# Modulation products in four column groups of TensorE, and linear attention's scores in 32x32 diagonal blocks, in a two-block transformer

**Trace summary.** The page is one execution under the profiler, slowest core; times in us unless marked ns, Lnnn a source line. Parts: engine busy times, 40 slices in busy tenths (PEclk is TensorE's granted clock), DMA queues, the critical chain, the costliest instruction groups (busy, mean ns, idle before and its releaser), DMA issues.

```text
span 2762.3 us, 32433 instructions
## 1 busy us (share of the span) xinstructions
PE 2515.9 (91%) x12361; PEld 2014.9 (73%) x12361; DVE 2080.6 (75%) x2252; ACT 1462.3 (53%) x1534; POOL 18.0 (1%) x29
## 2 busy tenths in 40 slices
PE   7998799977876999999999999999888999978998
PEld 3646577766455888888888888876777887868787
DVE  7886886676775898989898998996766554875554
ACT  2413333433143777777777777764545444544543
POOL 0000000000100000000000000000000000000000
PEclk9997899999887999999999999999999999988999
DMA  8461257743142999999999999995213553503452
GB/s 285 142 191 40 98 206 275 251 157 122 63 153 74 370 354 361 349 355 362 356 361 375 361 361 359 354 345 170 89 47 107 179 187 102 183 1 107 138 183 92
DMA packets 274342, 598.12 MB, mean 217 GB/s; under 512 B 28721, under 2 KB 37247, under 8 KB 273025
## 3 DMA queue, kind: packets, MB, share of 16 engines
q1 hardware_dynamic: 252144, 580.30, 59.1%
q10 hardware_dynamic: 22034, 15.67, 2.0%
HBM read 594.87 MB, written 1.06 MB: 216 GB/s over the span
## 4 chain that ended last, share of the span: by engine, by line
PE 68%; DVE 24%; ACT 4%; issue 2%; DMA 1%; ACTq 1%; DVEq 0%; POOLq 0%
PE PS L215 65%; DVE WL L171 5%; PE PS L237 3%; DVE AR L171 2%; ACT WH L207 2%; DVE MOD L171 2%; DVE WF L171 1%; DVE MW L171 1%; DVE HF L171 1%; DVE H L171 1%; DVE SMALL L182 1%; DVE HTR L171 1%; DVE X L171 1%; DVE H L176 1%; ACT AR L207 1%
## 5 line engine op out<-in xcount | busy, mean ns | idle before, releaser
L171 DVE TENSOR_TENSOR WL<-RG,WH 128x1024 fp32r<-128x1024 f32 (+1 forms) x558 | 919.4, 1648 | 359.6 <-ACT WH L207 325.8
L207 ACT ACTIVATE WH<-RG 128x1024 fp32r<-128x1024 f32 (+1 forms) x558 | 781.8, 1401 | 615.8 <-PE PS L215 562.5
L215 PE MATMUL PS<-WH,HTR 128*128 128x512 f32 (+2 forms) x2856 | 834.3, 390 | 40.5 <-DVE HTR L171 14.2
L215 PEld LDWEIGHTS PS<-WH,HTR 128*128 128x128 f32 x2856 | 538.7, 190 | 153.7 <-DVE HTR L171 15.6
L215 PE MATMUL PS<-WL,HTR 128*128 128x512 f32 (+2 forms) x1428 | 497.1, 387 | 1.0 <-DVE WL L171 0.9
L215 PE MATMUL PS<-WH,ATR 128*128 128x512 f32 x1624 | 455.5, 392 | 17.8 <-DVE WL L171 9.8
L215 PEld LDWEIGHTS PS<-WH,ATR 128*128 128x128 f32 x1624 | 304.7, 189 | 82.3 <-DVE WL L171 16.3
L215 PE MATMUL PS<-MW,HTR 128*128 128x512 f32 x1332 | 330.1, 395 | 1.2 <-DVE MW L171 0.7
L215 PEld LDWEIGHTS PS<-WL,HTR 128*128 128x128 f32 x1428 | 271.5, 190 | 54.8 <-DVE WL L171 2.0
L215 PEld LDWEIGHTS PS<-MW,HTR 128*128 128x128 f32 x1332 | 244.5, 188 | 55.6 <-DVE MW L171 6.8
L171 DVE TENSOR_TENSOR MW<-RG,MW 128x2048 fp32r<-128x2048 f32 x112 | 256.8, 2293 | 12.0 <-DVE ATR L171 0.5
(11 more groups left out here) (230 smaller groups left out, 2013.6 us busy)
## 6 DMA issues: line engine op xcount, KB each, us to landing
RG<-in_moe_w_gate SPq DMA_DIRECT2D x112, 1024.0 KB, 5.7
RG<-in_moe_w_up SPq DMA_DIRECT2D x112, 1024.0 KB, 6.0
RG<-in_moe_w_down SPq DMA_DIRECT2D x112, 1024.0 KB, 6.2
RG<-in_w_ff SPq DMA_DIRECT2D x64, 1024.0 KB, 5.1
RG<-in_mod_w SPq DMA_DIRECT2D x48, 1024.0 KB, 5.2
RG<-in_w_in SPq DMA_DIRECT2D x34, 1024.0 KB, 5.9
RG<-in_w_out SPq DMA_DIRECT2D x16, 1024.0 KB, 5.1
RG<-in_ffn_w_gate SPq DMA_DIRECT2D x14, 1024.0 KB, 5.2
```

What stands on the lines that cost most here:

```text
L171: return self.did(lambda: self.e.tensor_tensor(o, a, b, op))
L207: return self.did(lambda: self.e.activation(o, a, f, bias=bias, scale=scale))
L215: return self.did(lambda: self.e.matmul(o, l, r, start=start, stop=stop))
```

**Timings so far.**

| | before |
|---|---|
| median of 3 runs | 2761.65 us |
| lowest, highest | 2755.59, 2763.31 us |
| span of the profiled execution | 2762.3 us |
| TensorE busy in the profiled execution | 2515.9 us (91%) |
| TensorE weight loads (overlap the matmuls) | 2014.9 us (73%) |
| VectorE busy | 2080.6 us (75%) |
| ScalarE busy | 1462.3 us (53%) |
| GpSimd busy | 18.0 us (1%) |
| TensorE's share of the chain that ended last | 68% |
| VectorE's share of that chain | 24% |

**Task.**

```python
c_act = jax.nn.silu(c)                                   # 1 x 1024
for layer in range(DEPTH):                               # 2
    mod = c_act @ mod_w[layer] + mod_b[layer]            # 1024 x 6144 weights a layer
    sh_m, sc_m, gt_m, sh_f, sc_f, gt_f = jnp.split(mod[:, None, :], N_MOD, axis=-1)
    h = x * (1 + sc_m) + sh_m
    u, q, k, v, g_out, a_low = jnp.split(h @ w_in[layer], IN_SPLITS, axis=-1)
    y_s5 = _s5_group(u, ...)
    y_gla = _gla_group(q, k, v, g_out, a_low, ...)
    y = jnp.concatenate([y_s5, y_gla], axis=-1) @ w_out[layer]
    x = _layer_norm(DN_ALPHA * x + (1 + gt_m) * y, ...)
    h = x * (1 + sc_f) + sh_f
    f = _swiglu(h, ...) if layer % 2 == 0 else _moe_swiglu(h, ...)
    x = _layer_norm(DN_ALPHA * x + (1 + gt_f) * f, ...)

# linear attention, for each chunk of 64 tokens and each of 4 heads (keys of 64, values of 128)
o_inter = jnp.einsum('bhik,bhkv->bhiv', q_c * jnp.exp(b_c), state)
diff = b_c[:, :, :, None, :] - b_c[:, :, None, :, :]
decay = jnp.exp(jnp.where(causal[:, :, None], diff, -jnp.inf))
scores = jnp.einsum('bhik,bhjk,bhijk->bhij', q_c, k_c, decay)
o_intra = jnp.einsum('bhij,bhjv->bhiv', scores, v_c)
k_dec = k_c * jnp.exp(b_last - b_c)
new_state = jnp.exp(b_last[:, :, 0, :])[..., None] * state + jnp.einsum('bhjk,bhjv->bhkv', k_dec, v_c)
```

**Change tried.** All six modulation products (three groups of 4 x 512 columns a layer) go to TensorE. Rows of 128 inputs k = 0 to 3 of a load go each to one column group of the array, that is to PSUM partitions 32k to 32k+3; the four partial rows are copied to SBUF together and summed by a further matmul against a selector (K_SEL, SELB), which also lays them out in columns or broadcasts them for the gates. The modulation of layer 1 moves from VectorE in the feed-forward (removed there) into `mixers0` (columns 0 to 2047) and `mixers1` (gates and columns 3072 to 5119).

In linear attention each level is computed only in the 32x32 blocks on the diagonal (level 0: the block to its right, of the odd 32 queries against the even 32 keys), so that the two halves of the sequence of all seven levels of one head take 448 columns of one PSUM bank. A head's mask and sum are one product, one reduction and one combination instead of two products and a reduction for each half. The parts of the output that come from the states are computed ahead of the scores' part, in the same PSUM bank. The orders of `start`, `mixers0` and `mixers1` are new.

```diff
     j, i = np.meshgrid(r, r, indexing="ij")
-    for lev in range(NLEV):
+    jb, ib = np.meshgrid(r % 32, np.arange(32), indexing="ij")
+    c[:, K_MASK:K_MASK + 32] = r[:, None] // 32 % 2 == 0
+    for lev in range(1, NLEV):
         s = 32 >> lev
-        m = (j // (2 * s) == i // (2 * s)) & (j // s % 2 == 0) & (i // s % 2 == 1)
-        c[:, K_MASK + lev * 128:K_MASK + (lev + 1) * 128] = m
-    c[:, K_MASK + 6 * 128:K_MASK + 7 * 128] = j == i
+        m = (jb // (2 * s) == ib // (2 * s)) & (jb // s % 2 == 0) & (ib // s % 2 == 1)
+        c[:, K_MASK + lev * 32:K_MASK + (lev + 1) * 32] = m
+    c[:, K_MASK + 6 * 32:K_MASK + 7 * 32] = jb == ib
...
-    ("mixers0", "v"): "bsgmgggmsgsgsssbggmggsggbgggggggmgsbgbgmggsggggggggmgsggggssggsgggggg",
-    ("mixers1", "a"): "sgmssggggbbsggggggssggggggggssgmsg",
...
 
-        SUMS = ((0, 2048),), ((2048, 1024), (5120, 1024))
-
-        def plan_sums(i):
-
-            for k in (i % 4 * 2, i % 4 * 2 + 1):
-                row = w["mod_w"][1, k * 128:(k + 1) * 128, :].rearrange("p (a n) -> p a n", a=2)
-                src = (row[:, 0:1, 0:2048], row[:, :, 2048:3072])[i // 4]
-                m = len(SUMS[i // 4])
-                W.plan(("sums", i, k), src, m, 2048 // m, raw=W.raw_added)
-
-
-        SUMS_BY = (), (0,), (1, 2), (3,), (4, 5), (6,), (7,)
+        GATES = (4, 5, 10, 11),
+        MODS = (0, (0, 1, 2, 3)), (0, GATES[0]), (0, (6, 7, 8, 9)), (1, (0, 1, 2, 3)), (1, GATES[0]), (1, (6, 7, 8, 9))
...
 
-        MODS = (0, 0, 4), (0, 4, 1), (0, 5, 1), (0, 6, 4), (0, 10, 1), (0, 11, 1), (1, 6, 4)
-
         def pe_mod(pe, i):
-            l, n0, m = MODS[i]
+            l, ns = MODS[i]
             pe.wait_ge(silu_v, 0, "c")
-            for n in range(n0, n0 + m):
+            for m, n in enumerate(ns):
                 for ld in W.of["mod", l, n]:
                     yield
-                    if n == n0 and ld.g == 0:
-                        pe.wait_ge(mod_v, i)
+                    if m == 0 and ld.g == 0:
+                        pe.wait_ge(mod_v, 0, "clear" if i == 0 else f"done{i - 1}")
                     pe.wait_ge(W.landed[ld.slot], ld.use)
                     for k in range(4):
-                        c = ld.g + k
-                        if m == 1:
-                            x = pe.mm(PS[:, 3, :], CBC[:, c, :], ld.dst[:, k, :], c == 0, c == 7)
-                        else:
-                            x = pe.mm(PS[0:4, 3, :], CZ[:, c, 3 - n + n0:7 - n + n0], ld.dst[:, k, :],
-                                      n == n0 and c == 0, n == n0 + 3 and c == 7)
+                        x = pe.mm(PS[32 * k:32 * k + 4, 3, :], CZ[:, ld.g + k, 3 - m:7 - m], ld.dst[:, k, :],
+                                  m == 0 and ld.g == 0, m == 3 and ld.g == 4)
                     x.then_inc(W.raw_used)
-            if m == 4:
-                yield
-                pe.wait_ge(mod_a, 0, f"rows{i}")
+            yield
+            pe.wait_ge(mod_a, 0, f"rows{i}")
+            if ns in GATES:
+                for r in range(4):
+                    if r:
+                        yield
+                        pe.wait_ge(mod_v, 0, f"gate{i}{r - 1}")
+                    pe.mm(PS[:, 3, :], SELB[:, r, :], ROW4[:, :], True, True).then_inc(mod_pe, f"gate{i}{r}")
+            else:
                 for j in range(4):
-                    x = pe.tr(PS[:, 3, 4 * j:4 * j + 4], ROW4[0:4, j * 128:j * 128 + 128], KC[0:4, K_ID:K_ID + 4])
+                    x = pe.mm(PS[:, 3, 4 * j:4 * j + 4], ROW4[:, j * 128:j * 128 + 128], KC[:, K_SEL:K_SEL + 4], True, True)
                 x.then_inc(mod_pe, f"columns{i}")
 
         def a_mod(a, i):
-            l, n0, m = MODS[i]
-            a.wait_ge(*W.of["mod", l, n0 + m - 1][1].raw)
-            a.act(ROW4[0:4, :], PS[0:4, 3, :], ACT.Copy).then_inc(mod_a, f"rows{i}")
+            l, ns = MODS[i]
+            a.wait_ge(*W.of["mod", l, ns[3]][1].raw)
+            a.act(ROW4[:, :], PS[:, 3, :], ACT.Copy).then_inc(mod_a, f"rows{i}")
 
         def v_mod(v, i):
-            l, n0, m = MODS[i]
-            if m == 1:
-                dst = (GTM if n0 < 6 else GTF)[:, n0 % 2 * 512:n0 % 2 * 512 + 512]
-                v.wait_ge(*W.of["mod", l, n0][1].raw)
-                v.wait_ge(gate_in, 2)
-                v.stt(dst, PS[:, 3, :], 1.0, dst, ADD, ADD).then_inc(mod_v)
+            l, ns = MODS[i]
+            if ns in GATES:
+                for r in range(4):
+                    yield
+                    dst = (GTM, GTF)[r // 2][:, r % 2 * 512:r % 2 * 512 + 512]
+                    v.wait_ge(mod_pe, 0, f"gate{i}{r}")
+                    v.wait_ge(gate_in, 2 * l + 2)
+                    v.stt(dst, PS[:, 3, :], 1.0, dst, ADD, ADD).then_inc(mod_v, f"gate{i}{r}" if r < 3 else f"done{i}")
                 return
+            yield
             v.wait_ge(mod_pe, 0, f"columns{i}")
-            a_ = 48 * l + 4 * n0
+            a_ = 48 * l + 4 * ns[0]
             v.tt(MC[:, a_:a_ + 16].rearrange("p (n j) -> p n j", n=4), PS[:, 3, 0:16].rearrange("p (j n) -> p n j", j=4),
-                 MB[:, a_:a_ + 16].rearrange("p (n j) -> p n j", n=4), ADD).then_inc(mod_v)
+                 MB[:, a_:a_ + 16].rearrange("p (n j) -> p n j", n=4), ADD).then_inc(mod_v, f"done{i}")
...
-                a.dma(dst, rowb(w["mod_b"][0, i * 1024:(i + 1) * 1024])).then_inc(gate_in)
-
-
-
-        sums_v, sums_in, sums_pe, sums_a = signal("sums_v"), signal("sums_in", by=16), signal("sums_pe"), signal("sums_a")
-        HROW = H[:, :, :].rearrange("p t n -> p (t n)")
-        SUMS_AT = (HROW,), (GTM, ROWT)
-
-        def v_sums_clear(v):
-            for at in (HROW, GTM, ROWT):
-                x = v.ms(at, 0.0)
-            x.then_inc(sums_v, "clear")
...
-
-        ROW_SUMS = [(GTM, GTM, h) for h in range(2)] + [(ROWT, GTF, h) for h in range(2)]
-
-        def pe_row_sums(pe):
-            for i, (src, dst, h) in enumerate(ROW_SUMS):
-                yield
-                if i:
...
@@ -851,13 +790,12 @@
         qT, kT, bT, tA, tB = (WF[:, 3072 + 512 * i:3584 + 512 * i].rearrange("p (c n) -> p c n", c=2) for i in range(5))
         QB = WF[:, 5632:6656].rearrange("p (o c n) -> p o c n", o=2, c=2)
         KD = two(WF[:, 6656:7168])
-        SR = WF[:, 7168:7424].rearrange("p (o n) -> p o n", o=2)
+        SRA, SRB = (WF[:, 7168 + 128 * i:7296 + 128 * i].rearrange("p (h t n) -> p h t n", h=2, t=2) for i in range(2))
...
                       PR1[r0:r0 + 64, ch // 2, 1024 + c * 256:1280 + c * 256], True, True).then_inc(gla_pe, f"st{ch}{c}")
             for c in range(2):
-                def scores(i):
-                    t, hh = TH[i]
-                    p0 = hh * 64
-                    if i or c:
-                        pe.wait_ge(gla_v, l, f"m{c if i else 0}{(i - 1) % 4}")
-                    for lev in range(7):
-                        o = PS[:, 1, lev * 128:(lev + 1) * 128] if lev < 4 else PS[:, 2, (lev - 4) * 128:(lev - 3) * 128]
-                        kk = KE[p0:p0 + 64, lev, tok(t)] if lev < 6 else kT[p0:p0 + 64, c, tok(t)]
-                        qq = QE[p0:p0 + 64, lev, tok(t)] if lev < 6 else qT[p0:p0 + 64, c, tok(t)]
-                        x = pe.mm(o, kk, qq, True, True)
-                    x.then_inc(gla_pe, f"sc{c}{i}")
-
-                def out(i):
-                    t, hh = TH[i]
-                    p0 = hh * 64
-                    oo = PS[:, 0, t * 256 + hh * 128:t * 256 + (hh + 1) * 128]
-                    pe.wait_ge(gla_v, l, f"SR{c}{i}")
-                    x = pe.mm(oo, SR[:, hh], PR1[:, t, 1024 + (2 * c + hh) * 128:1152 + (2 * c + hh) * 128], True, False)
-                    for o in range(2):
-                        ch = 2 * t + o
-                        if ch:
-                            if i:
-                                pe.wait_ge(gla_pe, l, f"o{c}{i - 1}")
-                            x = pe.mm(oo, QB[p0:p0 + 64, o, c, tok(t)], STT[p0:p0 + 64, ch - 1, c, :], False, o == 1)
...
+                                x = pe.mm(PS[32 * b:32 * b + 32, 1 + hh, o:o + 32], kk[:, j:j + 32], qq[:, i:i + 32], True, True)
+                    x.then_inc(gla_pe, f"sc{c}{hh}")
+
+                def place(t, hh):
+                    return PS[:, 0, t * 256 + hh * 128:t * 256 + (hh + 1) * 128]
+
+                def before():
+                    pe.mm(PS[:, 0, :], KC[0:1, K_ID + 1:K_ID + 129], KC[0:1, 0:512], True, False)
+                    for hh in range(2):
+                        r = slice(hh * 64, hh * 64 + 64)
+                        if hh:
+                            pe.wait_ge(gla_pe, l, f"b{c}0")
+                        for ch in range(1, 4):
+                            t, o = ch // 2, ch % 2
+                            x = pe.mm(place(t, hh), QB[r, o, c, tok(t)], STT[r, ch - 1, c, :], False, False)
+                        x.then_inc(gla_pe, f"b{c}{hh}")
+
+                def within(hh):
+                    for t in range(2):
+                        cols = slice(1024 + (2 * c + hh) * 128, 1152 + (2 * c + hh) * 128)
```

(155 more changed lines are left out.)

73 lines of the change are left out of this document (25 added, 48 removed).

**Forecast.** The prediction took the chain as mostly TensorE with VectorE in between, the change acting in the first 790 us. Its terms, 22 + 8 + 4 + 11 + 16 - 6 = 55 us off 2761.65, gave 2707 us, range 2668 to 2750.

**After the run.** Run time went up by 0.94%.

The changed kernel took 2785.3 us (median of 4 runs, 2782.44 to 2790.59) against 2762.48 us for the kernel before, run beside it. The ratio is 1.0094, with a 95% interval of 1.0073 to 1.0114: slower by 0.9%, where 2% faster was forecast.

A forecast was written before the change was run, and what follows sets the result against it.

The forecast's parts named there:

- 16 us for linear attention: Linear attention in both layers' mixers: fewer, shorter reductions and half the masking free about 17 us of VectorE a layer; 8 us counted each.
- charge of 6 us: Linear attention on TensorE: 448 small products replacing 112 large ones were expected to take 35 us, about as before; 6 us charged.
- The start, forecast 4 us shorter: Start stage: modulation work on TensorE shrinks, taking 4 us off, after which the start waits for DMA.
- the forecast had 40: Mixers: modulation takes 22 us off layer 0 and 8 us off layer 1; linear attention 16 us off, less 6 us charged.
- The forecast of 46 us: Modulation on TensorE: 192 products as 48 groups of four at about 0.95 us, against 124 us before, 78 us less work.
- The strongest way to the slow side: Column groups don't run at once: modulation 58 us more, small scores 30 more, VectorE 40 less, near 2800 us; slower given 0.09.
- VectorE's relief: Feed-forward: VectorE loses modulation sums, 18.8 us for one half and about as much for the other; 11 us counted off.

**Why the prediction was wrong.**

The forecast was 2707 us, 2% faster; measured were 2785.3 us, 0.9% slower (ratio 1.0094, interval 1.0073 to 1.0114).

**The cause of the outcome.** Two things cost about as much as each other, and each is by itself as large as the loss. First, linear attention's products of scores with values. In one column group they use 32 rows of the array and in the next 64, in turn, and then they do not overlap: 64 products took 36 us of TensorE in four sets of 9.0 us, where 16 large ones had taken 9.0 us in all, and the sets stand in the chain (in the mixers of layer 1 VectorE waited 12.4 and 13.2 us behind the two of them, and 5.1 and 5.9 us once they were fast). With 64 rows throughout and nothing else changed they took 7.5 us, and the kernel 2753.8 us, a ratio to before of 0.9989 instead of 1.0094. Second, the new orders of the steps. Three edits of them (the start stage as before; ScalarE's 17 small DMAs in layer 1 no longer ahead of its first copies; layer 0's modulation steps earlier) took the kernel to 2756.1 us, ratio 0.9985. With both mended it took 2723.5 us, ratio 0.9868: the two gains add up.

**The forecast stage by stage**, in us against the kernel before, from the profiled executions:

| stage | forecast | the change | three edits | and 64 rows |
|---|---|---|---|---|
| start | -4 | +13.5 | +0.6 | +0.7 |
| mixers of layer 0 | -27 | +5.6 | -3.2 | -15.2 |
| output projection, feed-forward | -11 | -21.1 | -21.9 | -21.9 |
| projection of layer 1 | 0 | -0.7 | +0.4 | -1.0 |
| mixers of layer 1 | -13 | +20.6 | +12.0 | -3.3 |
| output projection, router | 0 | +0.8 | +0.8 | +0.6 |
| experts, second block | 0 | +7.8 | -3.5 | +0.9 |
| sum | -55 | +26.5 | -14.8 | -39.2 |

The forecast's 16 us for linear attention and its charge of 6 us are put half into each mixer. Each column is one execution: that of the change was 5.3 us above the median of its kernel, that with the three edits 6.8 us below, the others within 1.4 us, so the first two sums differ from the medians (22.8 us more and 4.5 us less than before).

**The step that failed.** The sum charged "6 us" for small products, and counted only the scores' among them. Those were no charge at all: 448 of one shape took 12.6 us, less than the 35 us expected. The products with the values were left out of the sum, though the diff shows them with two sizes of rows in turn; they went from 9.0 to 36 us. The forecast asked whether column groups overlap, and took one answer for all of the products. The right question was which products follow one another in one shape.

**The second step that failed** was an omission too: the forecast said nothing of the new orders. It took as given that work taken off an engine comes off the path. The start, forecast 4 us shorter, was 13.5 us longer, though its modulation left TensorE earlier (at 44.4 us, 52.6 before), since VectorE now did S5's weights in front of the splits that the projection waits for (TensorE waited 11.6 us for these, and not at all before); with the old orders it was 0.4 us longer than before. So even there the 4 us did not come: VectorE has 97 us of work in a stage of 121 us.

**The mixers were also counted too high.** Even with both mended they gave 18.5 us (15.2 and 3.3), where the forecast had 40. This is a matter of size, and no run takes it apart into modulation, reductions and clock.

**The modulation on TensorE** was right in kind: the four column groups run at once, five sets of four in 4.47 us, and all 192 products took 61.7 us against 123.7 us for 128 before. The forecast of 46 us was too low, and in part that is the clock: five sets of four in a row took 4.47 us, 0.9 us each, but one at 255 us, where half of the clock was granted, took 1.89 us. The strongest way to the slow side that the forecast named, that column groups don't overlap, is not what happened to these products; put into one group they took 183.4 us, close to the 182 us that the forecast gave for this case, and the kernel 71 us more. (That way's own terms, 58 and 30 us more and 40 less, give 2810 us, not 2800.)

**VectorE's relief** was right in kind and too small. Without the sums beside the feed-forward that stage is 21 us shorter, where 11 us were counted: the forecast set the relief against TensorE's busy share of one window, but VectorE's busy time fell by 43.1 us there (246.28 to 203.19), and TensorE's waits for VectorE's splits with it, from 13.3 to 0.8 us. In the kernel before, 14 of these sums stood in the chain that ended last, with 24.6 us (378 to 383, 414 to 424 and 492 to 502 us); the forecast had taken its one window, busy for 36.6 of 40 us, for the whole. Sixteen loads of 1 MB left the stage too, and with them 13.9 us in which ScalarE had waited there for loads; no run separates the two. The reductions fell by 20.6 us (27.0 to 6.4).

**What stays open.** In the mixers TensorE was granted 0.66 to 0.72 of its clock after the change, against 0.83 and 0.84 before (means over stretches at the two levels of 1.2 and 2.4 GHz). In layer 0 it was busy for less time there than before (105.6 us, 127.7 before), in layer 1 for more (103.7 us, 88.9 before). What the clock costs was not measured by itself; it is inside the stages' figures. Nor was a set with 32 rows in all column groups tried, so that the turn of shapes as the cause, and not the shape of 32 rows, is argued and not shown; nor other mixes of shapes. The loss of the start stage was shown for its three strings together, not for one.

**What to carry to other kernels.**

When products are cut into small tiles of TensorE, list every sequence of them with its shape, and keep the shape (the number of rows above all) the same from one to the next, with zeros where it needs filling: 64 products of mixed shape took 36 us, and 7.5 us in one shape. After moving work between engines, compare stage by stage at common events before judging the change: here a gain of 1.3% was hidden behind an order that issued DMAs ahead of a copy on the path, another that left a tail of loads, a third that put one engine's side work first, and the tiles of one kind of product. When work comes off an engine whose program is in order, look at what now stands in front of the step that the others wait for.

**What the runs showed of the hardware that was not expected.**

- Sixteen products of 128 columns in four column groups, with 32 and 64 rows in turn, take 9.03 us; with 64 rows throughout 1.93 us, although half of them use more of the array. The granted clock was 0.50 in both.
- 56 score products of 64 rows and 32 columns, twice (224 records), keep TensorE busy for 2.1 to 3.4 us: 9 to 15 ns a record.
- Four column groups with 128 rows and 512 float32 columns take 0.9 us together (5 sets in 4.47 us), as long as one alone did before (0.95 us).
- The issue of 17 small DMAs held ScalarE for 8.7 us.
